# Another order for the experts' weight transfers: second-matrix pairs alternating with first- and third-matrix tiles

## The edit

In each block, the first three tiles and the last two pairs of the block before are issued as they were. After them the order was pair 0, pair 1, tile 3, pair 2, tile 4, tile 5, pair 3, tile 6, tile 7 (counted from 0); now it is tile 3, pair 0, tile 4, pair 1, tile 5, pair 2, tile 6, pair 3, tile 7. What each transfer waits for is the same.

```diff
                         down_pair(b - 1, 5)
                     else:
                         sp.wait_ge(unit_done, EXP_U)
+                    up_tile(b, 3)
                     down_pair(b, 0)
+                    up_tile(b, 4)
                     down_pair(b, 1)
-                    up_tile(b, 3)
+                    up_tile(b, 5)
                     down_pair(b, 2)
-                    up_tile(b, 4)
-                    up_tile(b, 5)
+                    up_tile(b, 6)
                     down_pair(b, 3)
-                    up_tile(b, 6)
                     up_tile(b, 7)
                 down_pair(MOE_BLOCKS - 1, 4)
                 down_pair(MOE_BLOCKS - 1, 5)
```

## What the kernel has to compute

```python
def swiglu(h, w1, w3, w2):
    return (jax.nn.silu(h @ w1) * (h @ w3)) @ w2

def moe_swiglu(h, router_w, w1, w3, w2):
    logits = (h @ router_w).astype(F32)
    top_v, top_i = lax.top_k(logits, TOP_K)
    probs = jax.nn.softmax(top_v, axis=-1)
    gates = jnp.sum(jax.nn.one_hot(top_i, N_EXPERTS, dtype=F32) * probs[..., None], axis=-2)
    out = jnp.zeros_like(h)
    for e in range(N_EXPERTS):
        out = out + gates[..., e:e + 1] * swiglu(h, w1[e], w3[e], w2[e])
    return out
```

## Baseline

| what | value |
|---|---|
| time, median of 3 runs | 3006.28 us (3000.74 to 3008.23) |
| the profiled execution's own time | 3010.02 us |
| its span | 3008.2 us |
| TensorE (PE) busy | 2885.8 us, 96% |
| TensorE weight loads (PEld) busy | 2495.8 us, 83% |
| VectorE (DVE) busy | 1824.9 us, 61% |
| ScalarE (ACT) busy | 1155.6 us, 38% |
| queue of SyncE's transfers (q1) | 390.56 MB, 42.1% of 16 engines |
| tiles of the blocks: splits on ScalarE (L1734) | 80, 109.0 us busy, idle before them 64.2 us, 33.1 us of it until a transfer landed |

### Profiler output for the unedited kernel

How to read it: one execution, slowest core, us unless ns; L and a number is a source line. 1 busy time by engine, 2 the same in 40 slices (tenths; PEclk the granted TensorE clock), 3 DMA queues, 4 the chain that set the end, 5 groups by cost and what they waited for, 6 DMA issues and landing times.

```text
span 3008.2 us, 42850 instructions
## 1 busy us (share of the span) xinstructions
PE 2885.8 (96%) x17456; PEld 2495.8 (83%) x17456; DVE 1824.9 (61%) x2923; ACT 1155.6 (38%) x1655; POOL 0.2 (0%) x4
## 2 busy tenths in 40 slices
PE   6999999989999999899999999999999999999998
PEld 5889998879998667688888767888888888887998
DVE  4657778655556656577576556654557745567655
ACT  3345443443444545332222344322223222245544
POOL 0000000000000000000000000000000000000000
PEclk9999999979999999799999999999999999999999
DMA  9838766466767778356453221443434646522563
GB/s 314 259 120 240 227 212 206 133 177 196 231 181 291 286 289 331 92 168 194 126 173 119 60 85 43 127 150 100 134 120 133 196 119 175 164 81 85 160 179 125
DMA packets 557034, 511.41 MB, mean 170 GB/s; under 512 B 14307, under 2 KB 533542, under 8 KB 556710
## 3 DMA queue, kind: packets, MB, share of 16 engines
q1 hardware_dynamic: 477350, 390.56, 42.1%
q10 hardware_dynamic: 79488, 118.11, 12.3%
HBM read 507.57 MB, written 1.05 MB: 169 GB/s over the span
## 4 chain that ended last, share of the span: by engine, by line
PE 86%; DVE 6%; ACT 3%; DMA 3%; issue 2%; SPq 1%; ACTq 0%; DVEq 0%
PE bank L761 24%; PE bank L763 23%; PE bank L762 23%; PE bank L1070 3%; DMA weights_raw<-in_moe_w 2%; PE bank L963 2%; PE bank L789 1%; PE bank L1019 1%; DVE ring L2179 1%; PE bank L1021 1%; PE bank L1020 1%; DVE hn_split L2185 1%; DVE weights_split L2126 1%; DVE weights_split L2356 1%; ACT weights_split L1605 1%
## 5 line engine op out<-in xcount | busy, mean ns | idle before, releaser
L761 PE MATMUL bank<-hn_split,weights_split 128*128 128x256 f32 (+1 forms) x3096 | 1030.8, 333 | 43.2 <-DVE weights_split L2126 17.5
L762 PE MATMUL bank<-hn_split,weights_split 128*128 128x256 f32 (+1 forms) x3096 | 1013.1, 327 | 0.0
L763 PE MATMUL bank<-hn_split,weights_split 128*128 128x256 f32 (+1 forms) x3096 | 1012.8, 327 | 0.0
L2126 DVE TENSOR_TENSOR weights_split<-weights_raw,weights_split 128x1024 fp32r<-128x1024 f32 (+2 forms) x520 | 673.5, 1296 | 231.3 <-ACT weights_split L1605 230.4
L1605 ACT ACTIVATE weights_split<-weights_raw 128x1024 fp32r<-128x1024 f32 (+2 forms) x520 | 577.6, 1112 | 564.3 <-PE bank L763 523.2
L761 PEld LDWEIGHTS bank<-hn_split,weights_split 128*128 128x128 f32 x3096 | 601.2, 194 | 113.7 <-issue 47.1
L762 PEld LDWEIGHTS bank<-hn_split,weights_split 128*128 128x128 f32 x3096 | 601.6, 194 | 47.6 <-issue 1.9
L763 PEld LDWEIGHTS bank<-hn_split,weights_split 128*128 128x128 f32 x3096 | 601.0, 194 | 47.2
L761 PE MATMUL bank<-hidden_split,weights_split 128*128 128x256 f32 (+1 forms) x1177 | 387.9, 330 | 0.0
L763 PE MATMUL bank<-hidden_split,weights_split 128*128 128x256 f32 (+1 forms) x1177 | 385.7, 328 | 0.0
L762 PE MATMUL bank<-hidden_split,weights_split 128*128 128x256 f32 (+1 forms) x1177 | 385.6, 328 | 0.0
(11 more groups left out here) (413 smaller groups left out, 2799.1 us busy)
## 6 DMA issues: line engine op xcount, KB each, us to landing
weights_raw<-in_w_ffn_in SPq DMA_DIRECT2D x176, 512.0 KB, 5.2
ada_halves<-in_w_ada ACTq DMA_DIRECT2D x96, 768.0 KB, 4.8
weights_raw<-in_moe_w SPq DMA_DIRECT2D x80, 704.0 KB, 6.4
ada_halves<-in_ada_w ACTq DMA_DIRECT2D x54, 768.0 KB, 5.0
weights_raw<-in_moe_w SPq DMA_DIRECT2D x66, 512.0 KB, 5.4
weights_raw<-in_w_in SPq DMA_DIRECT2D x60, 512.0 KB, 5.6
expert_down<-in_moe_w SPq DMA_DIRECT2D x25, 1024.0 KB, 5.4
weights_raw<-in_w_ffn_out SPq DMA_DIRECT2D x32, 768.0 KB, 4.7
```

Of the source, the lines that this page charges most:

```text
L761: mm(ps, wh, xh, start=first, stop=False)
L762: mm(ps, wh, xl, start=False, stop=False)
L763: return mm(ps, wl, xh, start=False, stop=last)
L2126: tt(split_view(slot, 1, kts, n), raw, split_view(slot, 0, kts, n).bitcast(F32), ALU.subtract)\
```

## Timing with the edit

The edit hardly moved the run time (+0.48%).

The change made the kernel slower. Five runs of it have a median of 3020.59 us (3017.3 to 3021.81), against 3007.61 us (3000.74 to 3008.26) for five runs of the kernel before. The ratio is 1.0048, with a 95% interval of 1.0036 to 1.006, so 11 to 18 us.

A forecast was written before the change was run, and what follows sets the result against it. TensorE paces the experts' blocks, and one queue at about 415 GB/s delays their late tiles. 3 x 4.5 + 3 - 1 = 15.5 us, with about 1 us for a lower clock, led to 3023 us, range 3012 to 3034.

The forecast's parts named there:

- The queue as the limit of the late tiles: Experts' blocks: one queue at about 415 GB/s; each pair between late tiles delays the next by most of 2.5 us.
- The idle queue ahead: Before the fifth tile: the queue idles there, and two pairs more, 5 us, must land after it.
- The sizes: Five blocks: 4.5 us each for third to fifth, 3 us for the second, minus 1 us for the first; 15.5 us.
- The clock: TensorE after longer waits: a lower granted clock, about 1 us.
- Nothing later to win time back: After the experts' blocks: nothing has room to win back the loss; no size given.
- The way to the other side: Blocks: early fourth tile removes waits, pairs delay no tiles; about 3 us less per block, about 2991 us; chance of faster 0.05.

The follow-up runs named there:

- two late pairs: Against the changed kernel, pair 1 moved ahead of tile 4 and pair 2 ahead of tile 5, leaving two pairs behind the fifth tile: 3006.47 us.
- the two kernels with one late pair: The kernel before (3007.61 us), and the changed kernel reordered so that only the fourth tile's place differs from before (3004.73 us); one pair behind the fifth tile.

## Looking back

### Why the prediction was right

The main cause: in the new order two more of the second matrix's pairs per block (pairs 1 and 2) stand behind transfers that cannot start before about the middle of the block. There they share a queue at its full rate with the last tiles that TensorE needs. In the profiled executions the five blocks, from the first split to the silus of the fifth, became 16.4 us longer (291.6 against 275.2 us). With the same order and half the bytes in just these two pairs they were 13.0 us shorter again (278.6 us), and the kernel took 3007.81 instead of 3020.59 us (1.0015 and 1.0048 times the kernel before, with intervals that do not touch).

- **The queue as the limit of the late tiles, right.** The prediction counted 3.5 us for a tile and 2.5 us for a pair at 415 GB/s. In the changed kernel the last three tiles of the third block are split 6.02 and 5.99 us apart, where TensorE would take one every 3.83 us. With two late pairs the gaps were 3.47 us without a pair between and 6.01 us with one. With half a pair between, it was 4.75 us.
- **The idle queue ahead, right.** It said that the pairs had used a gap before the fifth tile and now leave it empty. In the 10 us before that tile's issue in the third block the DMA engines were 0.97 busy before and 0.18 after.
- **The sizes, right on the whole.** It took 4.5 us for each of the third to fifth block, 3 us for the second and minus 1 us for the first, 15.5 us. Measured: 4.71, 4.66, 3.31, 4.32 and minus 0.58 us, 16.4 us. The second block was undersized by 1.3 us, and that was the clock and not the queue: with TensorE at a granted clock of 0.50 from 1044.5 to 1047.5 us, the time from the last tile's split to the silus was 6.64 us there, and 5.31 and 5.32 us in the third and fourth block. The fifth is the least sure, since both kernels lost time there to a low granted clock (0.54 over 3.7 us before, 0.52 over 4.4 us after).
- **The clock, right in kind; its size is not settled.** The prediction added 1 us for a lower granted clock after longer waits. In the changed kernel the time from the last tile's split to the silus was longer by 1.3 us in the second block and by 0.5 us in the fifth (5.80 against 5.31 us). But the kernel before lost 1.6 us in its fifth block in the same way (7.26 us from the last tile's split to the silus, 5.68 in its third). One profiled execution of each kernel can't tell what of this the change does.
- **Nothing later to win time back, not so in the profiled executions.** There the changed kernel lost 5.2 us less than the kernel before just behind the blocks (61.74 against 66.90 us from the first to the sixth tile transfer of the next layer), since the low clock held longer there in the kernel before. With only the fourth tile moved, and blocks as long as before, that stretch took 62.13 us and the time was as before, so it is most likely not the change's doing. That is why the two spans differ by 10.7 us and the blocks by 16.4. The medians of five runs differ by 13.0 us, and their interval of 11 to 18 us holds the blocks' loss.
- **The way to the other side, not there.** It was that the fourth tile's early start removes the waits and the pairs cost the tiles nothing, for about 2991 us. With the fourth tile moved alone the kernel took 3004.73 us, as before (ratio 0.999 to 1.001), and halving two pairs showed that the pairs do cost the tiles time.

What the prediction did not see is that the relation does not run on in the other direction. With all four pairs ahead of the fifth tile, and none behind it, the kernel took 3012.46 us: 7 us more than before. The fifth tile then waited up to 8.07 us in one piece, and about 6.0 us were lost to the low clock that followed these waits. The order of before, with three pairs in the gap and one behind, stands between two orders with longer blocks. With two behind, the blocks took 6.1 us more; the time, 3006.47 us, is not told apart from that of before (0.9998 to 1.002).

The Trainium skill says in "DMA: Bandwidth & Descriptors", section "Queues, rings and completion order", that a DMA engine consumes the descriptors of one ring in order, though a later one may finish its write before an earlier one. The trace agrees with the order: a tile issued behind a pair is split 6.0 us after the tile before it, as if the pair's bytes went first, and 3.47 us after it when no pair stands between.

### What to carry to other kernels

Where one queue carries both transfers with a deadline and transfers that are needed much later, the order of the program decides which stretch carries the bytes. Look for the stretches where the queue idles because the next transfer is gated, and put the patient transfers ahead of that gate, as many as fit before the gated one is due and no more. An even alternation looks fair, but it takes capacity from the gated transfers just when they have no slack; the time of the late stretch is then its bytes over the queue's rate. Forecast in this way, the loss with more pairs behind the gate came out (15.5 us expected in the blocks, 16.4 measured). The gain with fewer did not (5 to 8 us expected, 7 us lost): there, what counts is whether the gated transfer itself still lands in time.

### What the runs showed of the hardware

- One queue held 414 to 415 GB/s with tiles and pairs mixed, and the gaps between late tiles follow the bytes between them: 3.47, 4.75 and 6.01 us for 1.442, 1.966 and 2.490 MB in the third block. In the changed kernel the same holds in the second and fourth block (6.01 to 6.03 us for 2.490 MB), but not in the fifth, where a gap of 7.44 us for 2.490 MB is not explained. The Trainium skill, in "DMA: Bandwidth & Descriptors", section "Where 436 GB/s comes from", lets the memory side bind such loads at about 358 GB/s for a core, as half of what two cores share. Here one core ran the kernel and its queue held more; the measurement decides.
- A wait of TensorE can cost more than its length. After an idle time of 3.66 us the granted clock was 0.50 for the next 3 us, and the time between two splits rose from 1.92 to 3.35 us. Three such places in one kernel added about 6.0 us (splits that took 3.35, 5.78 and 6.49 us in place of 1.92, 3.84 and 3.84). Shorter waits did it too: in the changed kernel's second block TensorE waited 1.90 and 1.93 us for the last two tiles, the clock was 0.50 for the 3 us behind them, and 1.3 us were lost. After waits like these in other blocks, where the next tile was still under way, the low clock cost nothing: in the third block the clock was 0.79 from 1095.6 to 1101.6 us, and the tiles still came 6.0 us apart.
- Executions of identical work differ in when the low clock falls. Up to the experts' blocks all these kernels run the same instructions, and yet the first split came at 940.05 us in the kernel before and at 933.56 us in the profile with two late pairs; the granted clock from 300 to 600 us was 0.95 and 0.97. Over all six profiles the first split lies between 933.53 and 941.60 us, so spans of single executions should not be compared here below some 8 us. The sums of the blocks agreed far better (275.2 and 275.1 us for the two kernels with one late pair), though single blocks of these two differ by up to 1.9 us, where one ran at the low clock.
